# Order of the products within a unit: all of one token half ahead of the other, in a split-precision decoder step

## The diff under test

The loop over the two token halves (`c`) goes outside the loop over `k`. The waits and the products in between stay with the first half. The number of products and of weight loads, their operands and the two PSUM banks are as before.

```diff
                 kk = KOF[phase]
-                for k in range(kk):
-                    if between is not None:
-                        between(k)
-                    for name, value in waits:
-                        pe.wait_ge(S[name], value + k)
-                    for w, hs in ((w_hi[s], (hi, lo)), (w_lo[s], (hi,))):
-                        for h in hs:
-                            for c in range(2):
-                                last = mm(pu[slot][:, PSO + HALF * c:PSO + HALF * (c + 1)], w[:, k, :],
-                                          h[:, k, HALF * c:HALF * (c + 1)],
-                                          start=(k == 0 and w is w_hi[s] and h is hi),
-                                          stop=(k == kk - 1 and w is w_lo[s]))
+                for c in range(2):
+                    for k in range(kk):
+                        if between is not None and c == 0:
+                            between(k)
+                        for name, value in waits if c == 0 else ():
+                            pe.wait_ge(S[name], value + k)
+                        for w, h in ((w_hi[s], hi), (w_hi[s], lo), (w_lo[s], hi)):
+                            last = mm(pu[slot][:, PSO + HALF * c:PSO + HALF * (c + 1)], w[:, k, :],
+                                      h[:, k, HALF * c:HALF * (c + 1)], start=(k == 0 and w is w_hi[s] and h is hi),
+                                      stop=(k == kk - 1 and w is w_lo[s]))
                 last.then_inc(S["unit_done"], 1)
```

## The program it belongs to

```python
bg, cg, u = jnp.split(h @ w_in, 3, axis=-1)          # mix_in: 1024 -> 3072
return (bg * y) @ w_out, st                          # mix_out: 1024 -> 1024
up, st = causal_conv(h @ w_up, prev, conv_w, conv_b) # up: 1024 -> 5632
u, g = jnp.split(up, 2, axis=-1)
return (jax.nn.silu(g) * u) @ w_down, st             # down: 2816 -> 1024
kv = (hk @ w_kv)                                     # kv: 1024 -> 1536
qg = h @ w_qg                                        # q (and gates): 1024 -> 1024 + 48
return o.reshape(B, S, nq) @ w_out                   # attn_out: 1024 -> 1024
```

## Where the time went without the edit

| What | Value |
|---|---|
| Median of 3 runs | 1620.76 us (1619.18 to 1621.28) |
| Span of the profiled execution | 1618.2 us |
| TensorE matmul busy (PE) | 1511.9 us, 93% |
| TensorE weight load busy (PEld) | 1368.6 us, 85% |
| VectorE, ScalarE, GpSimd busy | 789.6, 609.6, 330.3 us |
| Matmuls, weight loads | 12225, 12225 |
| Share of the chain that ended last: matmuls of line 783 | 67% |

### Its profile

One profiled execution on the slowest core, in us unless ns is written; L12 is line 12 of the kernel. 1 busy time (PEld: TensorE's weight loads), 2 busy tenths in 40 slices (PEclk: granted clock), 3 DMA queues, 4 the chain that ended last, 5 costly groups with the idle time before them and its releaser, 6 DMA issues.

```text
span 1618.2 us, 32501 instructions
## 1 busy us (share of the span) xinstructions
PE 1511.9 (93%) x12225; PEld 1368.6 (85%) x12225; DVE 789.6 (49%) x1459; ACT 609.6 (38%) x1067; POOL 330.3 (20%) x336
## 2 busy tenths in 40 slices
PE   4899998899999999999988999997989999999996
PEld 3799996799999999889757755565949999999995
DVE  2534435666515664362132277656275663266634
ACT  3423333533323333252242266643353342233422
POOL 0011122011101112300003389951211110011120
PEclk9899999899999999999998899999989999999998
DMA  8523337333332333623963214643562333233321
GB/s 291 175 79 91 91 117 263 115 91 91 104 91 79 91 96 108 227 74 102 225 188 66 93 28 131 194 120 89 183 233 78 88 101 92 83 91 90 110 72 59
DMA packets 270472, 193.81 MB, mean 120 GB/s; under 512 B 32771, under 2 KB 236851, under 8 KB 270245
## 3 DMA queue, kind: packets, MB, share of 16 engines
q1 hardware_dynamic: 267761, 184.38, 38.1%
q10 hardware_dynamic: 2628, 8.33, 1.5%
HBM read 186.80 MB, written 10.45 MB: 122 GB/s over the span
## 4 chain that ended last, share of the span: by engine, by line
PE 77%; POOL 8%; DVE 8%; ACT 3%; SPq 2%; issue 1%; DMA 1%; DVEq 0%; ACTq 0%
PE pu L783 67%; POOL Pb L2120 8%; PE pu L719 2%; DVE x L1678 1%; PE pn L703 1%; PE pu L731 1%; PE pn L901 1%; DVE nt L1677 1%; PE pm L719 1%; DVE rstd L1645 1%; DVE nt L1658 1%; DMA xs<-in_x_prompt 1%; DVE Ss L1868 0%; DVE h_lo L1668 0%; PE pn L950 0%
## 5 line engine op out<-in xcount | busy, mean ns | idle before, releaser
L783 PE MATMUL pu<-h_hi,w_hi 128*128 128x260 f32 x2240 | 457.9, 286 | 21.0 <-DVE h_lo L1668 17.1
L783 PE MATMUL pu<-h_hi,w_lo 128*128 128x260 f32 x2240 | 454.5, 285 | 0.0
L783 PE MATMUL pu<-h_lo,w_hi 128*128 128x260 f32 x2240 | 454.4, 285 | 0.0
L783 PEld LDWEIGHTS pu<-h_hi,w_hi 128*128 128x128 f32 x2240 | 349.2, 191 | 28.1 <-issue 19.7
L783 PEld LDWEIGHTS pu<-h_hi,w_lo 128*128 128x128 f32 x2240 | 348.9, 190 | 0.0
L783 PEld LDWEIGHTS pu<-h_lo,w_hi 128*128 128x128 f32 x2240 | 348.6, 190 | 0.0
L1694 DVE TENSOR_TENSOR w_lo<-w_raw,w_hi 128x1024 fp32r<-128x1024 f32 (+1 forms) x164 | 215.7, 1316 | 245.3 <-ACT w_hi L1144 210.4
L1144 ACT ACTIVATE w_hi<-w_raw 128x1024 fp32r<-128x1024 f32 (+1 forms) x158 | 175.9, 1117 | 62.2 <-PE pu L783 62.2
L783 PE MATMUL pu<-act_hi,w_hi 128*128 128x260 f32 x832 | 167.8, 283 | 0.1
L783 PE MATMUL pu<-act_hi,w_lo 128*128 128x260 f32 x832 | 167.5, 283 | 0.0
L783 PE MATMUL pu<-act_lo,w_hi 128*128 128x260 f32 x832 | 167.3, 282 | 0.0
(11 more groups left out here) (313 smaller groups left out, 1634.4 us busy)
## 6 DMA issues: line engine op xcount, KB each, us to landing
w_raw<-in_ffn_w_up SPq DMA_DIRECT2D x88, 512.0 KB, 3.8
mw_z<-in_mod_w SPq DMA_DIRECT2D x14, 2048.0 KB, 13.0
w_raw<-in_ffn_w_down SPq DMA_DIRECT2D x32, 704.0 KB, 4.4
w_raw<-in_a_w_in SPq DMA_DIRECT2D x24, 512.0 KB, 3.7
mw_w<-in_mod_w SPq DMA_DIRECT2D x6, 2048.0 KB, 12.5
mw_h<-in_mod_w SPq DMA_DIRECT2D x4, 2048.0 KB, 11.0
w_raw<-in_w_kv SPq DMA_DIRECT2D x12, 512.0 KB, 3.6
w_raw<-in_a_w_out SPq DMA_DIRECT2D x8, 512.0 KB, 3.5
```

Of the source, the lines that this page charges most:

```text
L783: last = mm(pu[slot][:, PSO + HALF * c:PSO + HALF * (c + 1)], w[:, k, :], h[:, k, HALF * c:HALF * (c + 1)], start=(k == 0 and w is w_hi[s] ...
```

## On the chip

The edit cost 2.0% of the run time.

The changed kernel takes 1653.54 us (median of 4 runs, 1651.11 to 1656.20) against 1621.02 us before (4 runs, 1619.18 to 1622.66). The ratio is 1.0197, 95% interval 1.0182 to 1.0211: 2% slower, 32.5 us.

The account below looks back on a forecast made before the run. It took TensorE as the limit where the change acts. Down 14.4, kv 2.5, mix_in 2.5, up 3.6 and mix_out 1.4 sum to about 24 us, plus one or two for the clock: 1646 us, range 1639 to 1657.

Parts of the forecast that it names:

- The direction and the mechanism: Whole kernel: slower by about 1.6%, as more products are left once a first unit's last activation tile arrives; slower 0.90.
- Down phases: First units of four down phases: TensorE waits some 3.6 us, then has 36 products left instead of 6; 14.4 us more.
- The clock: At the new pauses: the granted clock may fall for a moment, adding one or two microseconds.
- kv: First unit of kv, waiting for h_lo tiles some 1.3 us apart: 21 more products left, 2.5 us.
- mix_in: First unit of mix_in, waiting for h_lo tiles, of the same kind as kv: 2.5 us more.
- the first passes of up: Two up phases that wait for h_lo: other products fill the wait, about 1.8 us each, 3.6 us in the sum.
- mix_out: Start of mix_out: last tile ready about 1.4 us after the first half would reach it; 1.4 us more.
- The distance between products: TensorE's product chain: 120 ns from one product to the next, expected to stay, as products and weight loads are kept.
- strongest way to the other side: Consecutive products into one bank 4 ns sooner: 9216 products give back 37 us, about 1608 us; chance of faster 0.06.

## Looking back

### Why the prediction was right, and which terms were too small

The main cause of the slowdown is that the first unit of a phase (one block of 128 output features, summed over 8 or 11 activation tiles) has more work left when its last activation tile arrives. With all products of the first token half ahead, TensorE reaches the last tile early, waits for it, and then still has the whole second half of the unit to do. With the new order in the nine units that wait alone, of 180, the kernel took 1655.3 us against 1621.2 us before; with the old order in these nine and the new one in all others it took 1616.6 us. So the loss is theirs alone, and the order costs nothing elsewhere. In the profiled executions 22.4 us of it lie at the four starts of the down phases: 14.1 us for the products left behind and 8.0 us for the clock that falls in the pause before them.

- **The direction and the mechanism** were right: 1646 us was forecast, in a range of 1639 to 1657 us, and 1653.5 us was measured. Two errors in the sum partly cancel: it has too little for the lower clock, and nothing for a shorter distance between products.
- **Down phases, forecast 4 x 3.6 = 14.4 us for 30 more products behind the last tile.** Right: TensorE waits 3.61 us at each of the four starts, where before it came to the last tile as the tile was ready. With these pauses filled by products without use, so that the clock stays up, each phase is 3.5 us longer than before (67.34 against 63.82 us), 14.1 us in all.
- **The clock, forecast one or two microseconds.** This is the term that was too small. In the first pause the granted clock falls from 1.00 to 0.50 of full speed, and some 26 products of the first down phase run 0.217 us apart and not 0.119 us: 26 x 0.098 = 2.5 us. The four down phases pay 8.0 us for it together (their length with the pauses empty less that with the pauses filled); the whole kernel was 10 us faster with them filled, but the rest of that lies where the filling changes nothing. The prediction had named this cost, and could have sized it from the kernel before, whose kv phase starts at the low level.
- **The Trainium skill** ("TensorE: Matmul & The Clock Gate", section "Loop structure matters more than you think") warns of a loop nest with a long DMA wait between matmuls, as the clock drops to half and the matmul behind the wait runs cold. The trace agrees for a wait of another kind, 3.61 us for a tile of GpSimd at the start of a phase: 0.50 behind the first of these pauses, and 1.00 with it filled.
- **kv, another phase whose first unit waits for tiles, forecast 2.5 us for 21 more products.** The phase is 4.8 us longer in the profiled execution. Before, the clock rose while tiles were still coming, with TensorE busy for 6.71 of the first 7.40 us, and what was left ran fast. After the change TensorE is busy for 7.22 of the first 9.20 us, and the 24 products of the second half begin at the low level. The stretches from the first product to the last tiles, and behind them, first before, then after (granted clock third from the end):

```profile
709.80:717.20 7.40, 6.71 (x37) 6.24 (x36) 6.43 (x11) 6.92 (x12) 0.00 (x0) 0.73 0.00 0
717.20:720.00 2.80, 2.75 (x23) 2.75 (x24) 0.59 (x1) 1.01 (x2) 0.31 (x1) 1.00 0.02 6
```

```profile
727.40:736.60 9.20, 7.22 (x23) 5.44 (x24) 7.52 (x12) 7.53 (x13) 0.00 (x0) 0.50 0.00 0
736.60:739.60 3.00, 3.00 (x16) 3.00 (x16) 0.00 (x0) 0.00 (x0) 0.00 (x0) 0.50 0.03 5
```

The low clock is not a fixed price of the order. In the kernel with the down pauses filled, kv has the same order and the clock rose in time:

```profile
723.40:729.70 6.30, 5.17 (x22) 4.28 (x22) 5.39 (x9) 5.33 (x9) 0.00 (x0) 0.71 0.00 0
729.70:732.70 3.00, 3.00 (x25) 2.97 (x25) 0.00 (x0) 0.00 (x0) 0.00 (x0) 1.00 0.00 0
```

From TensorE's last wait for a tile to the end of the first unit, kv took 1.5 us before, 3.9 us with the pauses filled, and 5.6 us in the changed kernel. So the products left behind cost 2.4 us, as forecast, and the clock some 1.7 us more. The whole phase was only 0.2 us longer than before with the pauses filled (72.72 us), since TensorE started it 5.6 us ahead of that last wait and not 7.4 us as before. What decides when the clock rises in kv was not tried.

- **mix_in, the first passes of up, and mix_out, forecast 2.5, 3.6 and 1.4 us.** The phases measured 2.5, 3.8 and 1.1 us longer, but the first two agree by luck. Their first units alone are 3.4 and 5.5 us longer, and the shorter distance in the units behind them, which the forecast did not count, gives back 0.9 and 1.6 us. A part of the 5.5 us is again the clock: in both up phases it falls to 0.50 for 3.4 us near the end of the first unit, where before it stayed at 1.00, and 16 products run 0.217 us apart, 16 x 0.098 = 1.6 us each. With the new order in the nine units alone, the clock stayed up at that place of the second layer, and its first unit was 0.8 us longer than before, not 2.8 us. The stretch in the second layer, in the changed kernel and with the nine units alone:

```profile
1238.10:1241.50 3.40, 3.40 (x16) 3.40 (x17) 0.00 (x0) 0.00 (x0) 0.00 (x0) 0.50 0.00 0
```

```profile
1236.60:1240.00 3.40, 3.40 (x31) 3.40 (x30) 0.00 (x0) 0.20 (x1) 0.00 (x0) 1.00 0.00 0
```

- **The distance between products, forecast unchanged at 0.120 us.** It fell by 0.8 ns in the second passes of up: 1056 products without a wait take 126.15 us and took 127.00 us. In the down phases it hardly fell: with the old order in their first units and the new one in the others they take 63.77 us, and took 63.82 us. The prediction's strongest way to the other side rested on such a fall, of 4 ns, and was right in kind and five times too large. It hides a part of the loss: with the old order kept in the waiting units, the rest of the change brings 4.6 us (ratio 0.9967, interval 0.9955 to 0.9980).

So the sum of the two profiled executions reads: 22.4 us at the starts of the four down phases, 14.9 us at the starts of the other five waiting phases, some 4 us less in all other units, and some 3 us more outside these products, together 36.2 us. The last three are differences of single executions and less certain than the first. The medians of four runs each differ by 32.5 us.

### What to carry to other kernels

Where a unit consumes tiles as they are made, count the work that is left when the last tile arrives: the loop over tiles belongs outside, and every product that a tile allows should stand at that tile. An order that is better for the steady stream can be kept for the units that don't wait. And a new pause on TensorE can be priced twice, as here: once as the wait (3.6 us), and once as the products behind it that run at the lower clock (1.5 to 2.5 us for each of these pauses).

### What the runs showed of the hardware

In the second passes of up, products of the same count and size stand slightly closer the less often neighbours change between the two token halves, and so between two PSUM banks: 127.00 us for 1056 products with a change at every product, 126.44 us with one after every third, 126.15 us with one or two for each unit. A cost of about 0.8 ns for each change would fit all three (47, 15 and 1 changes within a unit). But the down phases, whose units have 11 tiles and not 8, don't bear it out: their 528 products take 63.82 us with a change at every product, 63.81 us with one after every third, and 63.77 us with one for each unit behind the first, where 0.8 ns for each change would make a difference of some 0.4 us. So it is no general price of a change, and its cause is open. Whether it is the bank or the jump in the activation tile was not tried apart. That shared weights of neighbours are the reason fits less well, since the second and the third order have the same sequence of weights within a half.

The Trainium skill ("TensorE: Matmul & The Clock Gate", section "Back-to-back issue gap") gives N / 2.4 + 2.5 ns for an isolated gap at the full clock, by which 260 columns would be an estimated 111 ns; it adds that at small N this under-counts, as it leaves no time for weight loads. The traces show 119 to 120 ns in this stream of weight loads and float32 products, so the measurement decides here.

Pauses of the same 3.61 us did not all cost the same: behind the first and third the products ran slowly at once, and these down phases paid 2.5 us each for the clock. Behind the fourth they ran 0.12 us apart until 1569.2 us and only then 0.217 us apart, and this phase paid 1.5 us, as did the second. TensorE's timeline of the kernel after at the fourth:

```profile
1568.05 0.38 PE L782 MATMUL pu<-act_hi,w_hi 128*128 128x260 f32 x1 [3.61 <-POOL act_lo L2080]
1568.27 0.28 PE L782 MATMUL pu<-act_lo,w_hi 128*128 128x260 f32 x1
...
1569.23 0.41 PE L782 MATMUL pu<-act_hi,w_hi 128*128 128x260 f32 x1
1569.44 0.42 PE L782 MATMUL pu<-act_lo,w_hi 128*128 128x260 f32 x1
```

With 28 more products in each pause the clock stayed at 1.00. So filling the pauses with work that nobody needs was worth 8.0 us in the four down phases, without making the order a good one: the kernel was still 1.5% slower than before.
